# Step order of all five engines remade, constants loaded in two parts and later, low-rank product in one piece

### What is the reference?

```python
h = rmsnorm(x, norm_gain)
proj = h @ w_in          # 1024 -> 3600 columns
q, k, v, g_gla, gk_lr, u, b_gate, c_gate, g_conv = split(proj)
gk = log_sigmoid(gk_lr @ w_gk_up + b_gk) / 16       # rank 16
o, S_new = gla_chunked(q, k, v, gk, S0)             # 4 heads, dk 64, dv 128
o = rmsnorm(o, gla_norm_gain) * silu(g_gla)
hp = concat(conv0, c_gate * u)
yc = b_gate * sum(conv_w[j] * hp[:, j:j+L] for j in range(3)) * silu(g_conv)
out = x + concat(o, yc) @ w_out
y = rmsnorm(out, final_norm_gain)
# prompt: 8 x 2048 tokens, states start at zero; decode: 128 x 4 tokens from given states
```

### Which lines change?

The steps of all five engines stand in another order. Beside that: the low-rank product of stage 0 is one step for 512 tokens and no longer four; its weights load behind chunks 0 and 1; of the constants, the low-rank up-projection loads behind chunk 4, and the ones and masks behind chunk 7; the state of the decode convolution loads as second transfer of SyncE. The last tile's squares write their unused output to another tile and wait for a DMA in place of a ScalarE step. Helpers and waits:

```diff
-        idp_in, cb_in, lr_in = tally("idp_in", 16), tally("cb_in", 16), tally("lr_in", 16)
+        idp_in, cb_in, gk_in, lr_in = tally("idp_in", 16), tally("cb_in", 16), tally("gk_in", 16), tally("lr_in", 16)
...
                 b = bank(at, ("lr", i), act_low, "lr", i)
+                q.wait_ge(lr_in, 0)
                 hT_ready(i, range(4))
                 low_mm(b, slice(0, 512), HT[i % 2]).then_inc(pe_low.sem, pe_low.step("lr", i))
 
-            def low_tile(t, at=None):
-                b = bank(at, ("lr", 0), act_low, "lr", 0) if t == 0 else PS[banks[("lr", 0)]]
-                if t == 0:
-                    q.wait_ge(lr_in, 0)
-                hT_ready(0, [t])
-                ins = low_mm(b, slice(t * 128, (t + 1) * 128), HT[0])
-                if t == 3:
-                    ins.then_inc(pe_low.sem, pe_low.step("lr", 0))
-
             def gate_logits(i, p, at=None):
-                q.wait_ge(cb_in, 0)
+                q.wait_ge(gk_in, 0)
                 b = bank(at, ("gb", i, p), act_low, "e1", i, p)
                 q.wait_ge(act_low, "lr", i)
                 e.matmul(out=b[:], lhsT=wgk[:, p * 128:(p + 1) * 128], rhs=lr[:], start=True,
...
                 b = bank(at, ("ms", i, c), act_gla, "ln", i, c)
+                q.wait_ge(cb_in, 0)
                 q.wait_ge(act_gla, "sq", i, c)
                 e.matmul(out=b[:], lhsT=ones, rhs=SQ[c % 2][:], start=True, stop=True).then_inc(pe_gla.sem, pe_gla.step("ms", i, c))
 
...
                 b = bank(at, ("dec", "gb"), act_dec, "e1", 1)
+                q.wait_ge(gk_in, 0)
                 q.wait_ge(act_dec, "lrs")
...
                 cols = slice(k * 256, (k + 1) * 256)
-                q.wait_ge(act_norm, "rstd", "out", 3, 2)
+                q.wait_ge(hT_in[3], 3)
                 q.wait_ge(dve_out, "resq", k)
-                e.activation(out=junk[:, cols], in_=X[RES[3][3]][:, cols], func=AF.Square, accum_out=acc[:, k:k + 1]).then_inc(
+                e.activation(out=XS[0][:, cols], in_=X[RES[3][3]][:, cols], func=AF.Square, accum_out=acc[:, k:k + 1]).then_inc(
...
                     q.wait_ge(pe_gla, "ot", (n - 2) // 4, (n - 2) % 4)
+                q.wait_ge(cb_in, 0)
                 q.wait_ge(pe_gla, "at", i, c)
                 e.tensor_tensor(out=AM[c % 2][:], in0=ps("at", i, c)[:].rearrange("p (h n) -> p h n", h=4),
...
 
             set_ones()
+            set_query(1)
             set_scan()
             set_query(0)
             set_restart()
-            set_query(1)
```

TensorE's steps of stage 0 and the beginning of stage 1:

```diff
             burst(18, "burst0", at=0)
             x_transpose(0, 0, at=1)
             burst(6, "burst1", at=2)
-            low_tile(0, at=3)
-            x_transpose(0, 1, at=4)
-            burst(5, "burst2", at=5)
-            low_tile(1)
-            x_transpose(0, 2, at=6)
-            gate_tile(0, 0, at=7)
-            x_transpose(0, 3, at=0)
+            x_transpose(0, 1, at=3)
+            burst(5, "burst2", at=4)
+            x_transpose(0, 2, at=5)
+            gate_tile(0, 0, at=6)
             gate_tile(0, 1)
-            gate_tile(1, 0, at=1)
+            x_transpose(0, 3, at=7)
+            gate_tile(1, 0, at=0)
             gate_tile(1, 1)
-            low_tile(2)
             gate_tile(0, 2)
             gate_tile(1, 2)
-            low_tile(3)
+            key(0, 0, at=2)
             gate_tile(0, 3)
+            low(0, at=1)
+            query(0, 0, at=4)
+            gate_logits(0, 0, at=3)
+            key(0, 1, at=5)
+            gate_logits(0, 1, at=7)
+            query(0, 1, at=1)
             gate_tile(1, 3)
-            gate_logits(0, 0, at=2)
-            gate_logits(0, 1, at=5)
-            query(0, 0, at=4)
-            key(0, 0, at=6)
-            gate(0, 2, at=0)
-            gate(0, 3, at=3)
-            conv(0, 0, 0, at=2)
-            conv(0, 0, 1, at=5)
-            conv(0, 0, 2, at=7)
-            conv(0, 0, 3, at=6)
-            key(0, 1, at=1)
-            val(0, 1, 0, 2, at=4)
+            d_conv_in(at=3)
+            gate(0, 2, at=6)
+            conv(0, 0, 0, at=7)
+            conv(0, 0, 1, at=3)
+            key_transpose(at=2)
+            conv(0, 0, 2, at=4)
+            conv(0, 0, 3, at=5)
+            val(0, 3, 0, 2, at=0)
+            score(0, 3, at=6)
+            val(0, 0, 0, 2, at=7)
+            val(0, 0, 2, 4)
+            val(0, 1, 0, 2, at=2)
+            val(0, 0, 4, 6)
+            val(0, 2, 0, 2, at=1)
+            score(0, 0, at=3)
+            val(0, 2, 2, 4)
+            val(0, 2, 4, 6)
+            val(0, 3, 2, 4)
+            score(0, 2, at=4)
+            val(0, 0, 6, 8)
+            val(0, 2, 6, 8)
             val(0, 1, 2, 4)
-            query(0, 1, at=3)
-            key_transpose(at=2)
+            conv(0, 1, 0, at=3)
+            gla(0, 0, at=7)
+            conv(0, 1, 1, at=5)
+            norm_sum(0, 0, at=1)
+            conv(0, 1, 2, at=3)
             val(0, 1, 4, 6)
             val(0, 1, 6, 8)
-            val(0, 3, 0, 2, at=5)
-            score(0, 2, at=0)
...
+            conv(0, 1, 3, at=5)
+            score(0, 1, at=7)
+            conv(0, 3, 0, at=1)
+            gla(0, 1, at=5)
+            conv(0, 3, 1, at=7)
+            conv(0, 3, 2, at=0)
+            norm_sum(0, 2, at=1)
+            x_transpose(1, 1, at=6)
+            x_transpose(1, 2, at=7)
+            update(0, 1, at=2)
+            val(1, 0, at=1)
+            val(1, 2, at=7)
             val(1, 1, at=1)
-            x_transpose(1, 3, at=0)
-            conv(0, 3, 3, at=2)
-            norm_sum(0, 2, at=3)
-            x_transpose(1, 0, at=5)
-            conv(0, 3, 1, at=0)
-            val(1, 3, at=1)
-            conv(0, 3, 2, at=4)
-            gla(0, 3, at=5)
-            x_transpose(1, 2, at=0)
-            conv(0, 2, 3, at=6)
+            x_transpose(1, 3, at=6)
+            gla(0, 3, at=7)
+            norm_sum(0, 1, at=4)
+            conv(0, 3, 3, at=3)
+
+            gate(1, 3, at=0)
+            conv(1, 0, 1, at=1)
+            out(0, 1, 0, at=4)
+            out(0, 0, 0, at=6)
+            out(0, 2, 0, at=2)
...
```

GpSimd's loads:

```diff
 
             def w_load(c):
+                if c == C_G:
+                    q.wait_ge(x_in[0], "x", 0, 0)
...
             def lr_load():
                 e.dma_start(out=w_lr[:].rearrange("p k n -> p (k n)"), in_=w_lr_d).then_inc(lr_in.sem, lr_in.step(0))
-                q.wait_ge(x_in[0], "x", 0, 0)
+
+            def gk_load():
+                e.dma_start(out=wgk, in_=cb_d[:, CB_WGK:CBW]).then_inc(gk_in.sem, gk_in.step(0))
 
             def cb_load():
-                e.dma_start(out=cbf[:, 128:CBW], in_=cb_d[:, 128:CBW]).then_inc(cb_in.sem, cb_in.step(0))
+                e.dma_start(out=cbf[:, CB_ONES:CB_WGK], in_=cb_d[:, CB_ONES:CB_WGK]).then_inc(cb_in.sem, cb_in.step(0))
 
             def v_load(k):
...
 
-            lr_load()
             w_load(0)
             w_load(1)
-            cb_load()
+            lr_load()
             w_load(4)
+            gk_load()
             w_load(5)
             w_load(6)
             w_load(7)
+            cb_load()
             w_load(2)
             w_load(3)
             w_load(8)
```

SyncE's queue:

```diff
             x_load(0, 0)
+            d_conv_load()
             x_load(0, 1)
             x_load(0, 2)
             x_load(0, 3)
-            d_conv_load()
+            d_x_load()
+            ng_load()
             state_load(0)
-            d_x_load()
             fg_load()
-            ng_load()
             d_hT_load()
             state_load(1)
+            kz_load(1, 0)
             y_store(0, 1)
+            y_store(0, 2)
             x_load(2, 1)
             y_store(0, 0)
-            y_store(0, 3)
+            x_load(2, 2)
             x_load(2, 0)
-            x_load(2, 3)
-            kz_load(1, 1)
             hT_load(2, 1)
             res_load(1, 1)
-            d_conv_store()
+            kz_load(1, 1)
+            y_store(0, 3)
+            x_load(2, 3)
             hT_load(2, 0)
             res_load(1, 0)
-            kz_load(1, 0)
-            y_store(0, 2)
-            state_store(0)
             hT_load(2, 3)
             res_load(1, 3)
-            x_load(2, 2)
-            state_load(2)
             hT_load(2, 2)
             res_load(1, 2)
-            state_store(1)
-            state_load(3)
-            state_store(2)
+            kz_load(2, 0)
+            y_store(1, 1)
+            x_load(3, 1)
+            y_store(1, 0)
+            x_load(3, 0)
             kz_load(2, 1)
-            state_store(3)
-            res_load(2, 1)
-            kz_load(2, 0)
-            d_res_load()
-            y_store(1, 0)
-            y_store(1, 1)
-            x_load(3, 0)
-            x_load(3, 1)
-            y_store(1, 2)
-            x_load(3, 2)
-            hT_load(3, 0)
-            res_load(2, 2)
             hT_load(3, 1)
             res_load(2, 3)
             y_store(1, 3)
+            res_load(2, 2)
+            hT_load(3, 0)
+            x_load(3, 3)
+            state_store(0)
+            state_load(2)
+            hT_load(3, 3)
```

(372 more changed lines are left out.)

1042 lines of the change are left out of this document (363 added, 679 removed).

### What does the profiler show before the change?

The page is one execution under the profiler, slowest core; times in us unless marked ns, Lnnn a source line. Parts: engine busy times, 40 slices in busy tenths (PEclk is TensorE's granted clock), DMA queues, the critical chain, the costliest instruction groups (busy, mean ns, idle before and its releaser), DMA issues.

```text
span 327.4 us, 6263 instructions; the slowest of 8 cores (321.6 to 327.4 us)
## 1 busy us (share of the span) xinstructions
PE 302.0 (92%) x1935; PEld 148.1 (45%) x1935; DVE 217.8 (67%) x313; ACT 200.4 (61%) x431; POOL 84.4 (26%) x127
## 2 busy tenths in 40 slices
PE   6769999999869999998599899999999999999991
PEld 2444444555334664544244444454444444444551
DVE  5734453689265588973834878396889755778684
ACT  3564626965474767764656546577857674645655
POOL 3992011243200002652232901321034000303200
PEclk9999999999979999999999999999999999999997
DMA  7999999999443075696303573699250070030014
GB/s 189 189 160 156 158 161 257 191 173 192 154 98 125 7 236 123 173 190 127 99 0 70 124 172 151 202 194 267 53 156 17 22 229 12 14 128 0 20 64 193
DMA packets 33632, 42.93 MB, mean 131 GB/s; under 512 B 14456, under 2 KB 23296, under 8 KB 33344
## 3 DMA queue, kind: packets, MB, share of 16 engines
q1 hardware_dynamic: 28128, 30.42, 35.0%
q0 software_dynamic: 5184, 11.77, 21.5%
q10 hardware_dynamic: 288, 0.35, 0.3%
HBM read 38.10 MB, written 10.95 MB: 150 GB/s over the span
## 4 chain that ended last, share of the span: by engine, by line
PE 61%; DMA 24%; POOL 4%; issue 3%; DVE 3%; ACT 2%; SPq 1%; ACTq 0%; DVEq 0%; POOLq 0%
PE ps L311 34%; PE ps L420 15%; DMA X<-x_all 11%; DMA w_in_bf<-w_in_l 9%; PE ps L346 4%; POOL w_in_bf L2139 2%; DMA hT<-xs 2%; PE ps L442 2%; DMA gla_s<-X 1%; DMA X<-gla_in 1%; PE ps L399 1%; SPq L2379 1%; PE ps L403 1%; DVE xs L1530 1%; PE ps L410 1%
## 5 line engine op out<-in xcount | busy, mean ns | idle before, releaser
L311 PE MATMUL ps<-hT,w_in_bf 128*128 128x512 bf16 x752 | 172.1, 379 | 7.4 <-DMA w_in_bf<-w_in_l 3.2
L311 PEld LDWEIGHTS ps<-hT,w_in_bf 128*128 128x128 bf16 x752 | 71.4, 98 | 91.1 <-issue 12.0
L858 ACT ACTIVATE junk<-X 128x1024 bf16<-128x1024 f32 x30 | 31.6, 1052 | 30.6 <-DMA X<-x_all 17.2
L1668 DVE TENSOR_TENSOR X<-ps,X 128x512 f32<-128x512 f32 x30 | 20.6, 688 | 20.4 <-PE ps L420 20.0
L944 ACT ACTIVATE fs<-ps 128x512 f32<-128x512 f32 x32 | 18.9, 594 | 23.5 <-PE ps L311 23.0
L2186 POOL TENSOR_TENSOR fb<-fb,fs 128x512 f32<-128x512 f32 x16 | 22.0, 1375 | 37.3 <-DVE fb L1644 34.1
L420 PE MATMUL ps<-w_out_bf,mixG 128*128 128x512 bf16 x120 | 31.4, 385 | 0.0
L420 PE MATMUL ps<-w_out_bf,mixC 128*128 128x512 bf16 x120 | 30.8, 379 | 0.0
L346 PE MATMUL ps<-w_v_bf,hT 128*128 128x512 bf16 x128 | 30.6, 379 | 0.0
L1644 DVE SCALAR_TENSOR_TENSOR fb<-hp,idp_sb,fb 128x512 f32<-128x512 f32 x32 | 27.1, 847 | 2.5 <-ACT fb L1010 1.0
L2181 POOL COPY carry<-hp 128x2 f32<-128x2 f32 x16 | 4.9, 308 | 73.5 <-DVE hp L1631 73.5
(11 more groups left out here) (175 smaller groups left out, 418.7 us busy)
## 6 DMA issues: line engine op xcount, KB each, us to landing
X<-x_all SPq DMA_DIRECT2D x25, 512.0 KB, 5.5
y<-X SPq DMA_DIRECT2D x15, 512.0 KB, 3.0
w_in_bf<-w_in_l POOLq DMA_DIRECT2D x24, 256.0 KB, 24.5
w_out_bf<-w_out_l POOLq DMA_DIRECT2D x2, 1024.0 KB, 55.2
X<-gla_in SPq DMA_DIRECT2D x8, 256.0 KB, 6.6
gla_s<-X SPq DMA_DIRECT2D x8, 256.0 KB, 3.8
w_v_bf<-w_v_l POOLq DMA_DIRECT2D x4, 256.0 KB, 23.7
X<-x_all POOLq DMA_DIRECT2D x2, 512.0 KB, 37.8
```

Of the source, the lines that this page charges most:

```text
L311: ins = e.matmul(out=b[:], lhsT=w_in[:, c, kc, :], rhs=HT[i % 2][:, kc, :], start=(kc == 0), stop=(kc == KC - 1))
L858: e.activation(out=junk[:], in_=src[:], func=AF.Square, accum_out=st[:, n, 0:1]).then_inc(act_norm.sem, act_norm.step("sum", *name))
L1668: e.tensor_tensor(out=xb[:, cols], in0=ps("out", i, t, hf)[:], in1=xb[:, cols], op=ALU.add).then_inc(dve_out.sem, dve_out.step("res", i, t ...
```

### How fast was the old version?

| | us |
|---|---|
| time, median of 2 runs (329.53 to 332.33) | 330.93 |
| the profiled execution's own time | 328.94 |
| its span on the slowest core (core 7) | 327.4 |
| spans of the eight cores | 321.6 to 327.4 |
| VectorE busy | 217.8 |
| ScalarE busy | 200.4 |
| GpSimd busy | 84.4 |

### What happened to the run time?

The kernel now needs 3.8% less time.

| | before | after |
|---|---|---|
| median time, us | 329.02 (10 runs) | 316.80 (11 runs, 316.1 to 317.19) |
| ratio | 1 | 0.962, 95% interval 0.959 to 0.965 |
| span of the eight cores, us | 321.6 to 327.4 | 313.5 to 314.7 |
| profiled execution's own time, us | 328.94 | 316.22 |

The change makes the kernel 3.8% faster, 12.2 us, outside the predicted range. On another chip, runs of both gave 315.27 against 326.41 us, ratio 0.966 (0.965 to 0.968).

A forecast was written before the change was run, and what follows sets the result against it. TensorE was taken to set the pace, so only its idle time could be won: 330.9 - 2 - 2.6 - 1.5 + 2.5, about 327 us, within 320 to 336; chances 0.25 faster, 0.6 within 2%, 0.15 slower.

The forecast's parts named there:

- An order can win only idle time, and that is small: Whole kernel: TensorE sets the pace, busy 302.0 of 327.4 us; idle 7.3 us in first 30, 10.7 in 80 to 200.
- 2 us off at the start: Kernel start: key asked for first, its chunk loads first, most constants behind four chunks; 2 us off.
- The chunk wait of 2.47 us: At 20.3 us TensorE stood for the query's weight chunk, which comes third behind the constants.
- the forecast took to cost the same in one piece: Stage 0's low-rank product: four pieces took 0.3 us each while TensorE waited for tiles anyway, so no gain.
- 2.6 us off for the decode products: At 80 to 120 us: decode products move many products later, so the 2.6 us wait for decode activations goes.
- 1.5 us off at the start of stage 2: New order keeps more stage 1 products there; about half the 2.8 us wait for transposed activations goes, 1.5 us.
- 2 to 3 us back by new waits: Loss at stage 1's first gate product, close behind the last transpose, and from later output products, stores and loads.
- The feared stall on SyncE's decode stores: Stages 2 to 3: late decode state store holds up transposed activations, 6 to 8 us, giving 338 us; slower got 0.15.

### Why was the prediction wrong?

**The outcome and its cause.** The kernel went from 329.0 to 316.8 us because TensorE no longer reaches a product before its operand, and ScalarE no longer stands in its fixed program for an x tile with work for TensorE behind it. TensorE's idle time from 80 to 200 us fell from 10.7 to 1.0 us on the slowest cores, and ScalarE's standing for x tiles from 17.2 to 2.3 us. The gain has two main places. The first is the stretch from the first output product of stage 0 to the low-rank product of stage 1, where decode products stood: 5.4 us were lost there before and none after. The second is the way from there to the low-rank product of stage 2, some 3 to 4 us. Runs show the cause for the first: with the decode x loaded late again and the decode value products put back ahead of stage 1's low-rank product, the changed kernel took 321.45 us, 0.985 of the kernel before, where with the late load alone it took 315.56 us, 0.967. For the second place the traces show size and place, but no run shows which single step brings it.

**"An order can win only idle time, and that is small": right in kind, and its limit was taken wrongly.** The trace before had 10.7 us of idle time between 80 and 200 us, and it nearly all went. The forecast took 4.1 us of it, having looked at the two longest waits only (2.6 and 2.8 us). The rest were shorter waits, of 0.2 to 1.4 us each, on ScalarE's results; all of them went too. The clock is a part that was left out: after the 2.59 us wait for decode activations four products took 1.67 us in place of 1.03. In the changed kernel with that wait put back, TensorE stood 3.0 to 4.2 us on the eight cores; the mean core was 5.2 us later at the last product than without it, and the measured time 1.8% longer (0.985 against 0.967 of the kernel before, some 5.5 us). The Trainium skill (TensorE: Matmul & The Clock Gate, "HAM oscillation — how this bites in real kernels") says that waits between groups of matmuls, when they are long enough, bring the low clock back; the traces agree, with a mean clock of 0.83 from 90 to 100 us on the slowest cores of both kernels that have the wait, and 1.00 in the two changed kernels that don't. It isn't certain to fall: in the kernel before all eight cores had the 2.6 us wait, and on two of them the clock stayed at 1.00. One of these, core 1, took 19.1 us from the first output product to the low-rank product of stage 1, where the slowest core took 21.1 for the same products.

**2 us off at the start, from a shorter wait for weights: the wait didn't get shorter.** The chunk wait of 2.47 us became waits of 1.12, 0.70 and 0.86 us in the first 23 us and more later, since the DMA engines are busy without a break until 80 us (share 0.97 over the first 30 us, 1.05 from 30 to 80). TensorE's idle time up to the first output product was 8.0 us before and 8.1 after (mean of the six cores with complete records). That product came 1.2 us earlier all the same, at 84.4 us for 85.7 on the mean core. About half of this is the low-rank product, which the forecast took to cost the same in one piece: four pieces of 0.3 us each became one of 0.6. With the new loads and stage 0 alone, and the old order behind, the kernel took 331.51 us against 325.24, but with new waits where the two orders meet. So what the change's name puts first, the loads of constants and the low-rank product in one piece, accounts for some 1.2 us of the 12.2, as far as the time of the first output product shows it, and in front of the old order it was no gain.

**2.6 us off for the decode products: right in its mechanism, too small.** This place gave some 5 us on the mean core: the wait of 2.59, one of 1.41 just ahead (0.2 to 1.8 over the cores), which has the same cause, and the clock. Loading the decode x first in the old order took 3.0 us off (322.25 against 325.24). Yet the late load was not the cause by itself: made late in the changed kernel it cost nothing (315.56 against 315.27), though ScalarE stood 4 us for it. The cause is a late operand together with a consumer placed ahead of work that could have covered it.

**1.5 us off at the start of stage 2, because more of stage 1's products are kept for that place: too small, and not by the reason given.** Some 3 to 4 us came from the stretch between the low-rank products of stages 1 and 2. TensorE has no more work ahead of its first product on all four tiles of stage 2 than before, some 138 us at the full clock in both. The transposed activations of the last tile came 10.6 us earlier instead, at 150.0 us for 160.6 on the mean core; on the slowest cores SyncE issued the load of the last x tile at 130.71 us for 143.30. The wait for them was 2.8 us on the slowest core, but 1.1 on the mean core, of 3 us of idle time in this stretch; most of the rest were the shorter waits on ScalarE. Without any decode work the two orders still differed by 7.5 us (310.86 and 303.38), most of it between the same two products; there, in the old order, VectorE stood 6.1 us in a norm of a next-stage tile, for a load that ScalarE stood 5.9 us for, and TensorE stood 4.4 us for the query queued behind.

**2 to 3 us back by new waits: didn't come.** This is the step that failed most plainly: it was a guess, with no row behind it. From the first output product to the end of the products, TensorE's idle time fell from 8.3 to 0.5 us (mean of the six cores with complete records), and on the slowest core no wait above 0.4 us is left after the first 80 us. The feared stall on SyncE's decode stores in stages 2 and 3 didn't come either: those 0.5 us are all the idle time that the changed kernel has behind the low-rank product of stage 2.

**The range.** Its lower end of 320 us needed 11 us off the 330.9 of two executions; ten gave 329.0, so 1.9 us of the miss are the starting time. The idle time of the profile before outside the tail, 18 us, with more than half of it in places an order can change, would have allowed for the rest.

**What stays open.** Moving one chain of the second place by itself, the last x tile of stage 2 earlier in the old order, made the kernel slower: 330.60 against 326.41 us, and 326.78 with the decode x first. So the gain there is not had by one move of that kind, and no run here isolates which steps bring it. Placing the norms of stage 2 later on ScalarE and VectorE alone was not tried, and neither were the decode value products put early with the decode x kept early.

### What carries over to other kernels?

With fixed programs on every engine, look for the place where an engine that isn't the bottleneck stands for a transfer with work behind it that the bottleneck needs; the bottleneck's own wait list shows only what is left of that (waits of 0.2 to 2.8 us, 10.7 us in all, where ScalarE had stood 17.2 us in seven waits for x tiles). A late operand is harmless if its first consumer stands behind work that doesn't need it, and making one load earlier can push back its neighbours. Where the bottleneck engine is full on both sides of a wait, count the whole wait, and the slow clock behind it, as lost.

### What did the runs show of the hardware?

- The cost of a wait of TensorE was more than the wait: 4.16 us of standing was followed by seven 128x512 products in 2.67 us, where seven take 1.67, the mean granted clock of those 10 us being 0.83, that is, part at the full 2.4 GHz and part at 1.2. After a wait of 2.6 us the clock fell on six of the eight cores of the kernel before and stayed on two.
- How long a load took to land went with what was under way beside it: the 512 KB of the decode x took 20.1 us (core 1) with two 256 KB state loads issued ahead of it and two 512 KB loads of gain rows behind, and 12.3 us when it was issued 1.6 us earlier and ahead of all of them; the median x tile took 5.5 us.
- The kernel before took 329.02 us on one chip and 325.24 and 326.41 on two others, each over 10 or more runs; the changed one took 316.80 and 315.27. A comparison across chips can be off by 1%.
- The spread between the eight cores shrank from 5.8 us to 1.2 us with the waits. The time is the slowest core's, so this spread is part of the gain: the mean span fell by 10.9 us, the slowest by 12.7 us.
